# Hybrid encoder block on eight cores: the final norm split into pairs of token tiles, other places for the down projection's chunks, merged tail chunks, and a pause behind short chunks

### What does this kernel compute?

```python
h = rms_norm(x, norm_mix_g)
z = h @ w_in                                  # 1024 -> 2568 columns: u, v, q, k, v, forget logits
out_a = spatial_gating(gelu(u_a), gelu(v_a))  # 8 heads, blocks of 128 positions
out_b = forgetting_attention(q, k, v, f)      # 8 heads of 64, causal, softmax(qk/8 + c[t] - c[s]) v
x = x + concat(out_a, out_b) @ w_out          # 1024 x 1024
a = rms_norm(x, norm_ffn_g) @ w_up            # 1024 -> 2 * 2816
a = causal_depthwise_conv(a, width 3) + b_conv
g, val = split(a)
x = x + (silu(g) * val) @ w_down              # 2816 -> 1024
out = rms_norm(x, norm_final_g)
```

### What was edited?

- The plan gives OT, T and AT chunks a weight that is larger by REST = 1.5, and TensorE's loop counts those 1.5 units behind the chunk's last instruction, so the attention steps get that much ahead before the next linear chunk.
- AT takes two up pairs at a time: 11 chunks of 32 small matmuls in place of 22 of 16, one copy out of PSUM and one pair of VectorE operations each. Its staging buffer now lies in DUMPT.
- In the middle segments the down chunks stand behind pairs 0, 3, 6, 9, 12, 15 instead of 1, 3, 6, 8, 11, 13.
- In the middle segments the final norm is done for token tiles 0 and 1 behind pairs 7 and 8 and for tiles 2 and 3 behind pairs 17 and 18, with an inverse root for each two; stores follow behind pairs 9, 10, 19, 20, and x comes in two halves of 1 MB behind pairs 12 and 21.

```diff
--- before.py
+++ after.py
@@ -45,8 +45,10 @@
 N_LBANK = 6
 OT_AFTER = (NCH - 2, NCH - 1)
 DN_AFTER = {3: (1, 0), 5: (1, 1), 8: (2, 0), 11: (2, 1), 14: (3, 0), 17: (3, 1)}
-DN_MIX = {1: (1, 0), 3: (1, 1), 6: (2, 0), 8: (2, 1), 11: (3, 0), 13: (3, 1)}
-RS_AFTER = 15
+DN_MIX = {0: (1, 0), 3: (1, 1), 6: (2, 0), 9: (2, 1), 12: (3, 0), 15: (3, 1)}
+REST = 1.5
+OUT_AT = {9: 0, 10: 1, 19: 2, 20: 3}
+X_AT = {12: 0, 21: 1}
 SQ_AFTER = {2: 0, 7: 1, 13: 2, 19: 3}
 LBANK = (6, 7, 0, 1, 2, 3)
 
@@ -126,31 +128,31 @@
         c = []
         gap = {}
         for n in range(2):
-            c.append((("OT", 0, n, 0), 2.2))
+            c.append((("OT", 0, n, 0), 2.2 + REST))
         for n in range(2):
             c += [(("WO", 0, n, t), 8) for t in range(4)] + [(("WH", 0, n, 0), 8)]
         gap[len(c)] = 18
-        c += [(("T", 0, t, 0), 2.2) for t in range(4)] + [(("TH", 0, 0, 0), 1)]
+        c += [(("T", 0, t, 0), 2.2 + REST) for t in range(4)] + [(("TH", 0, 0, 0), 1)]
         for i in range(NS):
             for j in range(NCH):
-                if i == 0:
-                    c.append((("AT", 0, j, 0), 2))
+                if i == 0 and j % 2 == 0:
+                    c.append((("AT", 0, j, 0), 4 + REST))
                 c += [(("UP", i, j, a), 8) for a in range(2)]
                 if i == NS - 1 and j in DN_AFTER:
                     c.append((("DN", i - 1) + DN_AFTER[j], NCH))
                 if 0 < i < NS - 1 and j in DN_MIX:
                     c.append((("DN", i - 1) + DN_MIX[j], NCH))
                 if i + 2 < NS and j in OT_AFTER:
-                    c.append((("OT", i + 1, OT_AFTER.index(j), 0), 2.2))
+                    c.append((("OT", i + 1, OT_AFTER.index(j), 0), 2.2 + REST))
             if i + 1 < NS:
                 if i + 2 == NS:
-                    c += [(("OT", i + 1, n, 0), 2.2) for n in range(2)]
+                    c += [(("OT", i + 1, n, 0), 2.2 + REST) for n in range(2)]
                 for n in range(2):
                     c += [(("WO", i + 1, n, t), 8) for t in range(4)]
             for t in range(1 if i + 1 < NS else 4):
                 c += [(("DN", i, t, n), NCH) for n in range(2)]
             if i + 1 < NS:
-                c += [(("T", i + 1, t, 0), 2.2) for t in range(4)]
+                c += [(("T", i + 1, t, 0), 2.2 + REST) for t in range(4)]
         self.kinds = [k for k, _ in c]
         self.index = {k: n for n, k in enumerate(self.kinds)}
         self.cost, self.gap = [w for _, w in c], gap
@@ -333,7 +335,7 @@
             return plan.index[("DN", i - 1, (k - 2) // 5, 1)]
 
         TH = MASKH[:, :].bitcast(F32)
-        ATR = [T("ATR%d" % i, [128, 2, NT], F32) for i in range(2)]
+        ATR = [DUMPT[:, 128 * i:128 * i + 128].bitcast(F32) for i in range(2)]
         DMP = DUMPT[:, :]
         HBH = AG[1][:, 0:512].bitcast(BF16)
         XH = X[1][0:NT, 3, :]
...
@@ -572,13 +574,13 @@
                     sp.wait_ge(s_qk, st.last[m - NQR] + 1)
                 sp.dma_start(out=QR[m % NQR][:, :], in_=qsc[m % 4][:, (m // 4) * SEG:(m // 4 + 1) * SEG]).then_inc(s_q[m % NQR], 16)
 
-            def load_x(i):
+            def load_x(i, h):
                 if i >= 2:
-                    sp.wait_ge(s_ost, 16 * 4 * (i - 1))
+                    sp.wait_ge(s_ost[h], 16 * 2 * (i - 1))
                 elif i == 1:
                     sp.wait_ge(s_hbh, 1)
-                p = 2 * i + 1
-                sp.dma_start(out=X[i % 2][:], in_=x_d[p * SEG:(p + 1) * SEG, :].rearrange("(t p) f -> p t f", p=128)).then_inc(s_x[i % 2], 16)
+                r = (2 * i + 1) * SEG + h * 256
+                sp.dma_start(out=X[i % 2][:, 2 * h:2 * h + 2, :], in_=x_d[r:r + 256, :].rearrange("(t p) f -> p t f", p=128)).then_inc(s_x[i % 2][h], 16)
 
             def load_oa(i):
                 if i:
...
@@ -650,18 +653,18 @@
                     kind, i, a, b = plan.kinds[c]
                     if kind == "UP" and a == 4 and b == 0 and i + 1 < NS:
                         load_oa(i + 1)
-                    if kind == "UP" and a == 9 and b == 0 and i == 0:
-                        load_x(i + 1)
-                    if kind == "UP" and RS_AFTER + 2 <= a < RS_AFTER + 4 and b == 0 and 0 < i < NS - 1:
-                        store_out(i - 1, 2 * (a - RS_AFTER - 2))
-                        store_out(i - 1, 2 * (a - RS_AFTER - 2) + 1)
-                    if kind == "UP" and a == RS_AFTER + 4 and b == 1 and 0 < i < NS - 1:
-                        load_x(i + 1)
+                    if kind == "UP" and a in (9, 10) and b == 0 and i == 0:
+                        load_x(1, a - 9)
+                    if kind == "UP" and b == 0 and 0 < i < NS - 1 and a in OUT_AT:
+                        store_out(i - 1, OUT_AT[a])
+                    if kind == "UP" and b == 1 and 0 < i < NS - 1 and a in X_AT:
+                        load_x(i + 1, X_AT[a])
                 lin = upto
             for i in range(NS - 2, NS):
                 for t in range(4):
                     store_out(i, t)
-            sp.wait_ge(s_ost, 16 * 4 * NS)
+            for h in range(2):
+                sp.wait_ge(s_ost[h], 16 * 2 * NS)
 
 
         def scalar_engine(a):
...
@@ -865,9 +870,11 @@
                     a.copy(out=HTH[:, :, :], in_=bank16(b)[:, 0:8 * NT].rearrange("p (k t) -> p k t", k=8)).then_inc(e, 1)
                 elif kind == "AT":
                     a.wait_ge(s_lf, c + 1)
-                    if x >= 2:
-                        a.wait_ge(s_ahalo, x - 1)
-                    a.copy(out=ATR[x % 2][:, :, :], in_=bank(b)[:, 0:2 * NT].rearrange("p (a t) -> p a t", a=2)).then_inc(e, 1)
+                    if x >= 4:
+                        a.wait_ge(s_ahalo, x // 2 - 1)
+                    if x == 0:
+                        n_dump()
+                    a.copy(out=ATR[x // 2 % 2], in_=bank(b)[:, 0:4 * NT]).then_inc(e, 1)
                 elif kind == "UP":
                     u = 44 * i + 2 * x + y
                     j = 22 * i + x
@@ -876,7 +883,7 @@
                     a.wait_ge(s_lf, c + 1)
                     if j >= 2:
                         a.wait_ge(s_c0, u - 3)
-                    if 0 < i < NS - 1 and x == RS_AFTER and y == 0:
+                    if 0 < i < NS - 1 and x == 16 and y == 1:
                         final_sq(i - 1, 3)
                     if i == 0 and x == 1 and y == 0:
                         a.wait_ge(s_sqh, 1)
@@ -1212,11 +1219,11 @@
                 v.scalar_tensor_tensor(out=HB[t], in0=X[i % 2][:, t, :], scalar=ST[:, 57 + t:58 + t], in1=G2[:, :],
                                        op0=ALU.mult, op1=ALU.mult).then_inc(s_hb2, 1)
 
-            def final_rs(i):
-                v.wait_ge(s_sqf, 4 * i + 4)
-                x = ST[:, 24 + 4 * (i % 2):28 + 4 * (i % 2)]
+            def final_rs(i, lo=0, hi=4):
+                v.wait_ge(s_sqf, 4 * i + hi)
+                x = ST[:, 24 + 4 * (i % 2) + lo:24 + 4 * (i % 2) + hi]
                 step(v.tensor_scalar(out=x, in0=x, scalar1=EPS * D, scalar2=None, op0=ALU.add))
-                rsqrt(x, ST[:, 32:36], ST[:, 49:53])
+                rsqrt(x, ST[:, 32 + lo:32 + hi], ST[:, 49 + lo:49 + hi])
 
             def final(i, t):
                 v.scalar_tensor_tensor(out=X[i % 2][:, t, :], in0=X[i % 2][:, t, :], scalar=ST[:, 32 + t:33 + t], in1=GF[:, :],
@@ -1283,8 +1290,8 @@
                 if kind == "WO":
                     if i and x == 0 and y == 1:
                         gate(22 * i - 1)
-                    if x == 0 and y == 0:
-                        v.wait_ge(s_x[i % 2], 16 * (i // 2 + 1))
+                    if x == 0 and y % 2 == 0:
+                        v.wait_ge(s_x[i % 2][y // 2], 16 * (i // 2 + 1))
                     if x == 1 and y == 0:
                         p = plan.index[("WO", i, 0, 3)]
                         v.wait_ge(*emptied(p))
@@ -1304,11 +1311,12 @@
                         v.scalar_tensor_tensor(out=HBH[0:NT, :], in0=XH, scalar=ST[0:NT, 61:62], in1=G2[0:NT, :],
                                                op0=ALU.mult, op1=ALU.mult).then_inc(s_hbh, 1)
                 elif kind == "AT":
-                    at = ATR[x % 2][:, :, :]
+                    at = ATR[x // 2 % 2].rearrange("p (g t) -> p g t", t=NT)
+                    ah = AHALO[:, x:x + 2, :, :].rearrange("p x a t -> p (x a) t")
                     v.wait_ge(*emptied(c))
-                    v.tensor_scalar(out=AHALO[:, x, :, :], in0=at, scalar1=FLAG[:, 0:1], scalar2=None, op0=ALU.mult).then_inc(s_ah1, 1)
-                    v.wait_ge(s_ah1, x + 1)
-                    v.scalar_tensor_tensor(out=AHALO[:, x, :, 2:NT], in0=at[:, :, 0:NT - 2], scalar=FLAG[:, 1:2], in1=AHALO[:, x, :, 2:NT],
+                    v.tensor_scalar(out=ah, in0=at, scalar1=FLAG[:, 0:1], scalar2=None, op0=ALU.mult).then_inc(s_ah1, 1)
+                    v.wait_ge(s_ah1, x // 2 + 1)
+                    v.scalar_tensor_tensor(out=ah[:, :, 2:NT], in0=at[:, :, 0:NT - 2], scalar=FLAG[:, 1:2], in1=ah[:, :, 2:NT],
```

(41 more changed lines are left out.)

### What did one profiled run look like?

One profiled execution on the slowest core, in us unless ns is written; L12 is line 12 of the kernel. 1 busy time (PEld: TensorE's weight loads), 2 busy tenths in 40 slices (PEclk: granted clock), 3 DMA queues, 4 the chain that ended last, 5 costly groups with the idle time before them and its releaser, 6 DMA issues.

```text
span 2544.8 us, 67437 instructions; the slowest of 8 cores (2532.5 to 2544.8 us)
## 1 busy us (share of the span) xinstructions
PE 2293.5 (90%) x21518; PEld 1122.6 (44%) x21518; DVE 1860.9 (73%) x3418; ACT 1807.4 (71%) x2428; POOL 596.1 (23%) x674
## 2 busy tenths in 40 slices
PE   5898999986879999988998999899899989998997
PEld 2444444445444444434444444444444444444443
DVE  5877777763479957795778677768776786778686
ACT  3566666623768778877887887788787877887462
POOL 1000000001222222322333343323323332332241
PEclk9999999987989999999999999999999999999999
DMA  9989998777334333352335334433343344334231
GB/s 261 266 216 255 265 270 282 219 241 252 95 99 145 114 95 122 99 165 93 118 108 177 96 112 124 166 90 115 126 146 107 97 136 134 118 106 153 84 100 67
DMA packets 233843, 383.94 MB, mean 151 GB/s; under 512 B 18704, under 2 KB 181008, under 8 KB 230304
## 3 DMA queue, kind: packets, MB, share of 16 engines
q1 hardware_dynamic: 233216, 379.04, 48.5%
q10 hardware_dynamic: 288, 0.59, 0.1%
HBM read 318.09 MB, written 61.47 MB: 149 GB/s over the span
## 4 chain that ended last, share of the span: by engine, by line
PE 60%; DVE 14%; issue 12%; ACT 5%; SPq 4%; DMA 3%; DVEq 1%; ACTq 0%; POOL 0%; POOLq 0%; PEldq 0%
PE PS L1736 18%; PE PS L1746 10%; PE PS L1650 10%; PE PS L1627 9%; PE PS L1694 4%; PE PS L1474 3%; ACT PT L920 3%; PE PS L1469 2%; DVE Y L1241 1%; SPq L459 1%; SPq L519 1%; DMA vsc<-VSTG 1%; DVE X L1222 1%; ACT AG L893 1%; DVE ACTT L1250 1%
## 5 line engine op out<-in xcount | busy, mean ns | idle before, releaser
L920 ACT ACTIVATE PT<-PS 128x1024 bf16<-128x1024 f32 (+3 forms) x1152 | 1078.6, 989 | 267.5 <-PE PS L1627 234.2
L1403 POOL TENSOR_TENSOR VP<-VR,WG 128x520 bf16<-128x520 bf16 x288 | 426.2, 1480 | 1446.4 <-PE PS L1650 889.3
L1736 PE MATMUL PS<-HT,WR 128*128 128x512 bf16 x2816 | 734.9, 384 | 29.4 <-ACT AG L893 19.3
L1650 PEld LDWEIGHTS PS<-VP,PT 128*128 128x128 bf16 x8832 | 384.0, 99 | 353.8 <-issue 225.1
L1650 PE MATMUL PS<-VP,PT 128*128 128x65 bf16 x8832 | 469.5, 196 | 21.9 <-DVE OB L1198 21.0
L1627 PE MATMUL PS<-QR,KR 64*128 64x512 bf16 (+2 forms) x2304 | 364.8, 380 | 55.2 <-ACT PT L920 53.5
L1736 PEld LDWEIGHTS PS<-HT,WR 128*128 128x128 bf16 x2816 | 233.8, 98 | 219.1 <-issue 48.1
L1746 PE MATMUL PS<-WD,ACTT 128*128 128x512 bf16 x1232 | 319.2, 381 | 0.0
L1180 DVE TENSOR_TENSOR VP<-VR,WG 128x520 bf16<-128x520 bf16 x288 | 210.0, 733 | 136.4 <-PE PS L1650 134.6
L1277 DVE SCALAR_TENSOR_TENSOR Y<-AG,WC,Y 128x512 f32<-128x512 f32 x332 | 299.0, 905 | 0.0
L1263 DVE TENSOR_SCALAR Y<-AG,WC,BC 128x512 f32<-128x512 f32 x308 | 203.0, 685 | 114.8 <-ACT AG L893 114.5
(11 more groups left out here) (200 smaller groups left out, 2074.7 us busy)
## 6 DMA issues: line engine op xcount, KB each, us to landing
WR<-wusc SPq DMA_DIRECT2D x176, 512.0 KB, 3.6
VR<-vsc SPq DMA_DIRECT2D x288, 130.0 KB, 3.1
KR<-ksc SPq DMA_DIRECT2D x288, 128.0 KB, 3.2
XA<-x SPq DMA_DIRECT2D x15, 2048.0 KB, 15.0
WST<-w_up SPq DMA_DIRECT2D x44, 512.0 KB, 9.1
WR<-wosc SPq DMA_DIRECT2D x16, 1024.0 KB, 5.1
X<-x SPq DMA_DIRECT2D x8, 2048.0 KB, 10.7
out<-X SPq DMA_DIRECT2D x32, 512.0 KB, 2.8
```

What stands on the lines that cost most here:

```text
L920: a.activation(out=PT[s % NPT][:, :, d * 128:512], in_=sc[:, :, d * 128:512], func=AF.Exp).then_inc(s_exp, 1)
L1403: p.tensor_tensor(out=VP[1][n % NPR][:, :].rearrange("p (b c) -> p b c", b=8), in0=VR[n % NVR][:, :].rearrange("p (b c) -> p b c", b=8), i ...
L1650: r = pe.matmul(PSUM[:, o:o + 65], lhsT=PT[s % NPT][:, e, q * 128:(q + 1) * 128], rhs=VP[q // 2][n % NPR][:, (kb % 4) * VW + 65 * e:(kb % ...
L1736: r = pe.matmul(b, lhsT=WR[:, q % 4, k * 256 + y * 128:k * 256 + (y + 1) * 128], rhs=HT[:, k, :], start=(k == 0), stop=(k == 7))
```

### How fast was the old version?

| | before |
|---|---|
| median time | 2545.42 us |
| time of the profiled execution | 2546.45 us |
| its span, slowest core | 2544.8 us |
| spans of all cores | 2532.5 to 2544.8 us |
| PE busy | 2293.5 us (90%) |
| DVE busy | 1860.9 us (73%) |
| ACT busy | 1807.4 us (71%) |
| POOL busy | 596.1 us (23%) |

### What happened to the run time?

Run time went up by 1.2%.

| | before | after |
|---|---|---|
| undisturbed runs, us | 2542.8 to 2545.4 | 2572.2 to 2577.1 |
| profiled execution, its span | 2546.45, 2544.8 | 2572.16, 2570.6 |
| spans of all cores | 2532.5 to 2544.8 | 2558.5 to 2570.6 |

The ratio is 1.0116 with a 95% interval of 1.0102 to 1.0130: the change makes the kernel slower by 1.2%, some 29 us. (The plain median of its six runs, 2611.3 us, is higher because three of them were disturbed; the ratio leaves those out.) This is outside the predicted range and on its other side.

What follows compares the result with a forecast made beforehand. TensorE was taken to set the pace, so only its idle time could be won. Terms of 7, 6 and some 8 us summed to 21, counted as about 13 after give-back: 2532 us, range 2514 to 2550.

Steps and rivals of the forecast that it cites:

- VectorE's added operations: In each segment's final norm: two inverse roots' worth of small operations is added; no separate cost in us was given.
- the waits for the exponential stay: TensorE's waits for the exponential, 37.4 us, were to stay; ScalarE's bursts of squares untouched except for one tile.
- shorter bursts on VectorE: VectorE's final norm: one 1.7 us tile per burst should cut the 21.0 us attention-output stall by some 8 us.
- The merged tail chunks: Tail chunks, half as many and twice as long: 7 us back of 13.1 us waiting for ScalarE to empty a bank.
- The rest behind short chunks: Short transposes waiting for copies out of two alternating banks: a rest of 1.5 units hides part, 6 us.
- The way to the other side: Bursts, squares and down chunks hit more head-pair ends, or x's second half comes late: attention-output stalls double, about 2562 us.

### Why was the prediction wrong?

It forecast 2532 us, 0.5% faster; the kernel became 1.2% slower.

**The main cause of the measured outcome is the second inverse root that splitting the final norm adds in each of six segments.** With the norm alone put back in one place, its stores and loads with it, the kernel took 0.9994 of the time before, against 1.0116 with the split. With the norm in one place and one idle inverse root, twelve tiny operations, added behind up pair 7 of each middle segment, it took 1.0086: 0.9% of the 1.2%. With the split kept but the nine refining operations of each inverse root left out, it took 0.9967. An inverse root occupies VectorE for about 4 us, for two tiles (4.1 us) as for four (4.0 us, in the kernel before). Six of them are 24 us, and the idle one cost 23 us.

**The step that failed: VectorE's added operations were counted as free.** The prediction named them ("two inverse roots' worth of small operations is added"; it is one more a segment, two in place of one) and put no price on them. It took TensorE to set the pace wherever the change acts, since VectorE is busy for some 80 of 100 us in a good stretch. But that stretch has down chunks between its up pairs. Among up pairs without them VectorE has next to no slack. The kernel before, core 5, up pairs behind the final norm in segment 3, with no part of the norm and no down chunk among them (span; PE, PEld, DVE, ACT, POOL; granted clock; DMA):

```profile
1590.00:1613.00 23.00, 20.87 (x234) 10.47 (x233) 22.89 (x37) 20.85 (x29) 10.86 (x8) 1.00 0.68 223
```

VectorE is busy for 22.9 of 23 us, and has not stood idle since before the norm, which began at 1566.35: what the norm adds is not made up for among these pairs. The changed kernel, core 5, four up pairs of segment 3, 16 to 19, in which the second inverse root and its two scalings stand:

```profile
1590.00:1626.00 36.00, 26.77 (x255) 12.41 (x252) 31.71 (x56) 24.57 (x35) 11.36 (x14) 0.93 0.39 126
```

VectorE is busy for 31.7 of 36 us and TensorE for 26.8. There VectorE sets the pace, and what it is late by is handed on: to ScalarE's tanh, by that to the exponential, and by that to TensorE. The prediction's sentence that the waits for the exponential stay was wrong too: from 900 to 2300 us on core 5 they grew from 32.0 to 51.0 us.

**A second part of the loss is the clock.** Between 900 and 2300 us the split costs 20 us of TensorE idle time, against the kernel with the norm in one place, and about 11 us more because each matmul takes 101.4 instead of 100.5 ns. In one wait of 3.67 us the granted clock fell from 1.00 to 0.50 of full speed, the level of 1.2 GHz, and four matmuls behind it took 1.90 us against 1.02 us ahead of it. That all of the 11 us come this way is not shown. The prediction had no term for it.

**The claim that shorter bursts on VectorE stall TensorE less was right in sign for the wait that it named, and did not matter.** It counted 8 us less waiting for the normalised attention output, and got 4.4. The longest wait for the attention output fell from 8.7 to 4.0 us, and its total after 900 us from 21.0 to 16.6 us. But it is no merit of the split: with the norm in one place, one pair later than before, the total was 13.6 us between 900 and 2300 us. Nor does burst length decide. Moving the scalings one pair away from the inverse roots, with the same total work, gave 1.0136: the exponential's waits fell from 51.0 to 43.9 us and three others rose. My first theory after seeing the result, that two bursts of some 5 us each make two stalls where one made one, describes the trace, but a shorter burst with equal work did not help; equal work gave equal time.

**The merged tail chunks: the wait fell by more than forecast, and the gain was mostly given back.** I expected 7 of 13.1 us back; the wait went to 1.4 us in 1. From 700 to 900 us on core 5 TensorE was busy for 180 us before and 186 us after, the rows being

```profile
700.00:900.00 200.00, 180.32 (x2098) 92.64 (x2099) 169.04 (x314) 158.62 (x233) 50.21 (x76) 0.98 0.41 130
```

for the kernel before and

```profile
700.00:900.00 200.00, 186.15 (x2157) 95.72 (x2153) 166.83 (x289) 161.16 (x225) 59.29 (x77) 0.96 0.40 127
```

for the changed one: 59 matmuls more, small ones among them. By the starts of the exponentials, the attention steps from segment 1's second head pair to segment 3's first took 234 us before and 225 to 226 us after, on every core. With the norm and the down chunks put back, the whole kernel was still at 1.0009, so those 8 us were given back. By the same starts that happened at once: the steps of segment 3 took 185 us before (187 on one core), and 190 to 195 us in the two kernels with the norm in one place and the rest kept. Why is not settled. With the norm in one place and no rest the kernel took 0.9981, so some 5 us of all this can be kept; no run has the merged tail chunks alone.

**The rest behind short chunks: the 6 us were not there.** With the norm in one place the kernel took 0.9981 without the rest and 0.9994 with it. The waits for copies of the transposed tile, which it was to hide, did not shrink either: those of the next transpose were 5.7 us before and 5.6 us after.

**The way to the other side** that the prediction named, stalls for the attention output that double (2562 us), had the right sign and the wrong wait. It asked on which ends of head pairs the bursts fall, where the total time of VectorE was the question.

What stays open: 1.0116 - 1.0086, 0.3% or 8 us, between the split and the idle inverse root. The intervals overlap, and the scalings and squares in their new places were not tried alone.

On small operations the Trainium skill has, in "VectorE: DVE Perf Modes", section on the TRN2 errata, that VectorE's operations on SBUF run slower than specified by a fixed cost per instruction, so that its share is the larger the smaller the operand. The traces agree: the operation on 128x4 took 0.17 us before and the one on 128x2 takes 0.16 us after, so half the tiles cost as much as all. In "Perfetto Trace Analysis", section "Optimizing Scalar/DVE Operations", the Trainium skill says that where these engines "aren't saturated, but are causing bubbles on other engines, breaking up instructions may allow work to be completed sooner". Here the work was broken up and the bubbles grew, from 88.3 to 108.3 us of idle TensorE: the pieces had a fixed part that is paid once for each, and VectorE, at 73% of the span, was saturated for stretches, as in the 23 us above.

### What carries over to other kernels?

Price an operation added to an engine by the stretch that it stands in: an engine at 73% of the span was the limit among the up pairs, and there each added microsecond cost about one (24 us added, 23 us lost). Before splitting a job, price the part that each piece repeats; here that is the inverse root, 4.1 us for two tiles as for four, as much as three of the scalings of 1.3 us that it was to keep apart. And when a wait is moved or shortened, add up all waits, for the same lateness came back under the names of the exponential, the down chunk's bank and the output projection.

### What was not expected of the hardware?

A chain of dependent operations on two columns started one every 0.27 us though each took 0.16 us. In most inverse roots one of the twelve took 0.83 to 1.05 us instead, and the traces show what goes with it: one of GpSimd's multiplies (L1408 in the timeline above, from 1516.77, beside VectorE's 0.99 us from 1516.85). Over all eight cores this multiply overlaps 88 of the changed kernel's 104 inverse roots of the final norm; each of these 88 has one such long operation and takes 3.8 to 4.2 us, and each of the 16 others has none and takes 3.1 us. The kernel before shows the same with four tiles, 46 roots of 3.9 to 4.0 us and 10 of 3.1. So almost a quarter of an inverse root's time goes with GpSimd. No run moves the multiply away, so that it is the cause is not shown.

The same inverse root ahead of an output projection's addition, where VectorE mostly waits (14.5 of 27 us busy from 1613 to 1640 us in the kernel before, core 5), still cost 14 of its 24 us: TensorE waited 10.4 us instead of 2.3 for the additions that empty its two banks.
